# Two heads' probabilities side by side: six full transposes per block of attention instead of eight

### What is the reference?

```python
def attn_prompt(q, k, v, sink):
    ...
    kb = jnp.concatenate([kp[:, j:j + nc] for j in range(nkb)], axis=2)
    vb = jnp.concatenate([vp[:, j:j + nc] for j in range(nkb)], axis=2)
    ...
    s = jnp.einsum('bnqkgd,bnskd->bnkgqs', qc.astype(jnp.float32), kb.astype(jnp.float32)) * (HEAD_DIM ** -0.5)
    s = jnp.where(valid[None, :, None, None, None, :], s, NEG)
    p = sink_softmax(s, sink.reshape(N_KV_HEADS, GROUP)[:, :, None, None].astype(jnp.float32))
    o = jnp.einsum('bnkgqs,bnskd->bnqkgd', p.astype(vb.dtype), vb)
    return o.reshape(B, S, D_ATTN)
```

### What does the change do?

The two heads' probabilities of one unit are stored side by side, 2 x 192 = 384 columns, and transposed as three full squares: the first holds 128 keys of head 0, the third 128 keys of head 1, and the middle one the last 64 keys of head 0 above the first 64 keys of head 1. That makes six transposes in a block with 192 keys. The product with v of each head is then one matmul over 128 keys and one over 64 (partitions 0 to 63 for head 0, 64 to 127 for head 1). Where the tokens that a matmul needs don't lie on the partitions of vtok, they are read from a second copy of v, moved on by 64 tokens (vsh), which eight DMA transfers from SBUF to SBUF make, four for each pair of heads, issued from ScalarE's queue before block 0's loop and in block 17. The copy of the transposed probabilities by VectorE takes 768 columns, not 1024. The memsets of the zero columns ahead of attention go; one in each of the two sample blocks comes. Blocks 0, 1 and 16 keep four transposes.

```diff
--- before.py
+++ after.py
@@ -149,7 +149,7 @@
         q_sq = [by_token(sqsum[:, 0:4, :]), by_token(resid[:, 4:8, :])]
         k_sq = [merged[:, 0, :], merged[:, 1, :]]
         kG = [merged[:, 4, :], merged[:, 7, :]]
-        pt = sb("pt", [P, 2, 4 * P], F32, at_e + 6 * T * 4)
+        pt = sb("pt", [P, 6 * P], F32, at_e + 6 * T * 4)
         kout = sb("kout", [P, 2, WIN + DSEQ], F32, at_e + (5 * T * 4 + 31) // 32 * 32)
 
         w_raw, w_hi, w_lo = [], [], []
@@ -191,9 +191,8 @@
             assert at[0] <= end
             return t
         vtok = ta("vtok", [P, SEQ // P + 1, 2 * P])
-        prA = ta("prA", [P, 4, 2 * P])
-        prB = ta("prB", [P, 4, 2 * P])
-        prS = ta("prS", [P, 2, 2 * P])
+        pr = [ta(f"pr{i}", [P, 4 * 3 * CHUNK]) for i in range(2)]
+        vsh = ta("vsh", [P, NC // 2, 2, HD])
         kcs = ta("kcs", [P, 2, WIN])
         vcs = ta("vcs", [P, 2 * P])
         rq = ta("rq", [P, 2, 2, 2 * NC + 2])
@@ -245,7 +244,7 @@
         x_rhi, x_rlo = sem("x_hi_unscaled"), sem("x_lo_unscaled")
         h_scl, h_sqd = sem("heads_scaled"), sem("heads_squared")
         s_x = [sem(f"x_loaded{i}") for i in range(2 * len(CHUNKS))]
-        s_cache = sem("cache_loaded")
+        s_cache, s_vsh = sem("cache_loaded"), sem("shifted_v_copied")
         s_xres = [sem(f"residual_x_loaded{k}") for k in range(2)]
         s_wab = sem("lru_gate_weights_loaded")
         wx_loaded, wy_loaded = sem("wx_loaded"), sem("wy_loaded")
@@ -283,23 +282,22 @@
         def block_of(g):
             return divmod(g, NB)
 
-        def groups_of(b):
-
-            if b == NC:
-                return [(0, P, NC // 2), (P, P, None)]
-            if b < 2:
-                return [(0, CHUNK, 0)] if b == 0 else [(P, P, 0)]
-            m = (b - 2) // 2 if b % 2 == 0 else (b - 3) // 2
-            return [(0, P, m), (P, P, m + 1)]
-
-        def pr_of(b):
-            return prS if b == NC else (prA, prB)[b % 2]
-
         def keys_of(b):
 
             if b == NC:
                 return 2 * P - WIN - DSEQ, WIN + DSEQ
-            return (0, min(b + 1, 3) * CHUNK) if b % 2 == 0 else ((P, P) if b == 1 else (CHUNK, 3 * CHUNK))
+            n = min(b + 1, 3) * CHUNK
+            return 3 * CHUNK - n, n
+
+        def pr_of(g, e, u, at, n):
+
+            at += e * 2 * P if block_of(g)[1] == NC else (2 * u + e) * 3 * CHUNK
+            return pr[g % 2][:, at:at + n]
+
+        def shifted(e, chunk):
+
+            s = (chunk + 1) // 2
+            return vsh[:, s - 1 if e == 0 else s, e, :]
 
         def columns(b):
             return slice(SMP, T) if b == NC else slice(b * CHUNK, (b + 1) * CHUNK)
@@ -541,25 +539,48 @@
                 pe.wait_ge(a_nrm, g + 1)
                 if g:
                     pe.wait_ge(a_ev, g)
-                for i, (c0, kn, _) in enumerate(groups_of(b)):
-                    for v in range(2 * units_of(b)):
-                        last = nc.tensor.transpose(bank[6 + i][0:kn, v * P:v * P + P], pr_of(b)[:, v, c0:c0 + kn], ident)
+                if b == NC:
+                    for i in range(2):
+                        for e in range(2):
+                            last = nc.tensor.transpose(bank[6 + i][:, e * P:e * P + P], pr_of(g, e, 0, i * P, P), ident)
+                elif b < 2:
+                    at, n = keys_of(b)
+                    for e in range(2):
+                        for u in range(2):
+                            to = (2 * e + u) * P
+                            last = nc.tensor.transpose(bank[6][0:n, to:to + P], pr_of(g, e, u, at, n), ident)
+                else:
+                    for i, to in enumerate((0, 4, 2)):
+                        for u in range(2):
+                            out = bankpair[3].rearrange("p b n -> p (b n)")[:, (to + u) * P:(to + u + 1) * P]
+                            last = nc.tensor.transpose(out, pr_of(g, 0, u, i * P, P), ident)
                 last.then_inc(a_T, 1)
 
             def product(g):
 
                 a, b = block_of(g)
-                groups = groups_of(b)
                 pe.wait_ge(a_ev, g + 1)
                 if b == NC:
                     pe.wait_ge(s_cache, 32)
+                elif b > 1:
+                    pe.wait_ge(s_vsh, 64 * (a + 1))
                 n = units_of(b) * P
+
+                def times(e, v, rows, c0, first, last_):
+                    return nc.tensor.matmul(bank[3][64 * e:64 * e + 64, 0:n], v[rows, :], pt[rows, c0:c0 + n], start=first, stop=last_)
+
+                every, lower, upper = slice(0, P), slice(0, CHUNK), slice(CHUNK, P)
                 for e in range(2):
                     ch = slice(a * P + 64 * e, a * P + 64 * e + 64)
-                    for i, (_, kn, m) in enumerate(groups):
-                        v = vcs[0:kn, ch] if m is None else vtok[0:kn, m, ch]
-                        last = nc.tensor.matmul(bank[3][64 * e:64 * e + 64, 0:n], v, pt[0:kn, i, e * n:e * n + n],
-                                                start=(i == 0), stop=(i == len(groups) - 1))
+                    if b == NC:
+                        times(e, vtok[:, NC // 2, ch], every, e * P, True, False)
+                        last = times(e, vcs[:, ch], every, 2 * P + e * P, False, True)
+                    elif b < 2:
+                        last = times(e, vtok[:, 0, ch], slice(0, keys_of(b)[1]), e * 2 * P, True, True)
+                    else:
+                        two, one = ((b - 2, b), (b - 1, b - 2))[e]
+                        times(e, vtok[:, two // 2, ch] if two % 2 == 0 else shifted(e, two), every, e * 2 * P, True, False)
+                        last = times(e, vtok[:, one // 2, ch] if one % 2 == e else shifted(e, one), (lower, upper)[e], 4 * P, False, True)
                 last.then_inc(a_O, 1)
 
             def beside(s, p, n, ks):
@@ -893,7 +914,7 @@
                 sm, (at, keys), nu = small[g % 2], keys_of(b), 2 * units_of(b)
                 for v in range(nu):
                     e, u = (v // 2, v % 2) if nu == 4 else (v, 0)
-                    A(pr_of(b)[:, v, at:at + keys], bank[4 + e][:, u * 192:u * 192 + keys], ACT.Exp,
+                    A(pr_of(g, e, u, at, keys), bank[4 + e][:, u * 192:u * 192 + keys], ACT.Exp,
                       bias=sm[:, 1, v:v + 1], scale=rq[:, a, e, 2 * b + u:2 * b + u + 1], accum_out=sm[:, 4, v:v + 1])
                 act.wait_ge(a_sink, g + 1)
                 A(sm[:, 3, 0:nu], sm[:, 2, 0:nu], ACT.Exp).then_inc(a_exp, 1)
@@ -945,6 +966,17 @@
             for tt in range(6, 9):
                 v_out(tt)
 
+            def shift_v(a):
+
+                n = NC // 2
+                for e, (low, up) in enumerate(((slice(0, n), slice(0, n - 1)), (slice(1, n), slice(0, n)))):
+                    ch = slice(a * P + 64 * e, a * P + 64 * e + 64)
+                    act.dma_start(vsh[0:CHUNK, low, e, :], vtok[CHUNK:P, 0:low.stop - low.start, ch]).then_inc(s_vsh, 16)
+                    act.dma_start(vsh[CHUNK:P, up, e, :], vtok[0:CHUNK, 1 - e:up.stop + 1 - e, ch]).then_inc(s_vsh, 16)
+
+            act.wait_ge(v_free, 9)
+            shift_v(0)
+
             def fill_out(chunks):
                 for s, p, n in chunks:
                     if p < PAIR_G:
@@ -963,6 +995,8 @@
                     query_root(1)
                 if g:
                     att_hi(g - 1)
+                if g == NB:
+                    shift_v(1)
                 if g + 1 < BLOCKS:
                     exps(g + 1)
                 if g == 2:
@@ -1281,20 +1315,23 @@
                 dve.wait_ge(a_exp, g + 1)
                 link(D.tensor_tensor(sm[:, 5, 0:nu], sm[:, 4, 0:nu], sm[:, 3, 0:nu], ALU.add))
                 link(D.reciprocal(sm[:, 5, 0:nu], sm[:, 5, 0:nu]))
+                if b == NC:
+                    D.memset(pr[g % 2][:, 0:4 * P].rearrange("p (e n) -> p e n", e=2)[:, :, 0:at], 0.0)
                 for v in range(nu):
-                    last = D.tensor_scalar(pr_of(b)[:, v, at:at + keys], pr_of(b)[:, v, at:at + keys], sm[:, 5, v:v + 1], None, ALU.mult)
+                    e, u = (v // 2, v % 2) if nu == 4 else (v, 0)
+                    last = D.tensor_scalar(pr_of(g, e, u, at, keys), pr_of(g, e, u, at, keys), sm[:, 5, v:v + 1], None, ALU.mult)
                 last.then_inc(a_nrm, 1)
 
             def p_out(g):
                 b = block_of(g)[1]
-                groups, n = groups_of(b), 2 * units_of(b) * P
                 dve.wait_ge(a_T, g + 1)
-                if len(groups) > 1 and groups[1][1] == P:
-                    D.tensor_copy(pt[:, :, 0:n], bankpair[3][:, :, 0:n]).then_inc(a_ev, 1)
+                if b == NC:
+                    D.tensor_copy(pt[:, 0:4 * P].rearrange("p (i n) -> p i n", i=2), bankpair[3][:, :, 0:2 * P]).then_inc(a_ev, 1)
+                elif b < 2:
+                    n = keys_of(b)[1]
+                    D.tensor_copy(pt[0:n, 0:4 * P], bank[6][0:n, :]).then_inc(a_ev, 1)
                 else:
-                    for i, (_, kn, _) in enumerate(groups):
```

(6 more changed lines are left out.)

### Where does the old version spend its time?

How to read it: one execution, slowest core, us unless ns; L and a number is a source line. 1 busy time by engine, 2 the same in 40 slices (tenths; PEclk the granted TensorE clock), 3 DMA queues, 4 the chain that set the end, 5 groups by cost and what they waited for, 6 DMA issues and landing times.

```text
span 1813.4 us, 29834 instructions
## 1 busy us (share of the span) xinstructions
PE 1800.5 (99%) x11252; PEld 1751.6 (97%) x11252; DVE 838.4 (46%) x1580; ACT 561.4 (31%) x1109; POOL 499.2 (28%) x282
## 2 busy tenths in 40 slices
PE   9999999999999999999999999999999999999999
PEld 8998888899999999999999999999999999999999
DVE  7947757611257665112465555312555511555511
ACT  5535544400166775112133333100332200333300
POOL 3111111132232322333332333333222333333222
PEclk9989999999999999999999999999999999999999
DMA  4011000011111111111311111111111111111113
GB/s 162 28 38 32 24 25 24 24 50 47 47 38 52 40 38 50 44 39 45 143 46 47 43 39 45 47 46 47 46 46 46 41 40 46 46 46 46 46 46 121
DMA packets 28514, 89.21 MB, mean 49 GB/s; under 512 B 3472, under 2 KB 8496, under 8 KB 28464
## 3 DMA queue, kind: packets, MB, share of 16 engines
q1 hardware_dynamic: 25200, 82.52, 14.0%
q10 hardware_dynamic: 3264, 5.98, 0.9%
HBM read 83.74 MB, written 4.75 MB: 49 GB/s over the span
## 4 chain that ended last, share of the span: by engine, by line
PE 95%; DVE 2%; ACT 2%; issue 0%; DMA 0%; SPq 0%; ACTq 0%; DVEq 0%
PE banks L426 86%; PE banks L546 2%; PE banks L561 2%; PE banks L535 1%; PE banks L502 1%; PE banks L512 1%; PE banks L702 1%; PE banks L701 1%; DVE x_lo L1183 1%; DMA resid<-xT 0%; DVE x_lo L1168 0%; DVE resid L1176 0%; ACT prB L896 0%; DVE merged L1191 0%; DVE prB L1285 0%
## 5 line engine op out<-in xcount | busy, mean ns | idle before, releaser
L426 PE MATMUL banks<-x_hi,w_hi 128*128 128x354 f32 (+1 forms) x1752 | 579.4, 331 | 4.3 <-DVE x_lo L1168 2.9
L426 PE MATMUL banks<-x_lo,w_hi 128*128 128x354 f32 (+1 forms) x1752 | 570.0, 325 | 0.0
L426 PE MATMUL banks<-x_hi,w_lo 128*128 128x354 f32 (+1 forms) x1752 | 566.6, 323 | 0.0
L395 POOL TENSOR_SCALAR w_hi<-w_raw 128x1024 fp32r<-128x1024 f32 x137 | 156.7, 1144 | 1243.8 <-DMA w_raw<-W 1243.8
L426 PE MATMUL banks<-h_hi,w_lo 128*128 128x354 f32 (+1 forms) x1152 | 373.6, 324 | 0.0
L426 PE MATMUL banks<-h_lo,w_hi 128*128 128x354 f32 (+1 forms) x1152 | 373.4, 324 | 0.0
L426 PE MATMUL banks<-h_hi,w_hi 128*128 128x354 f32 (+1 forms) x1152 | 373.1, 324 | 0.0
L426 PEld LDWEIGHTS banks<-x_hi,w_hi 128*128 128x128 f32 x1752 | 331.5, 189 | 8.7 <-DVE x_lo L1168 2.9
L397 POOL TENSOR_TENSOR w_lo<-w_raw,w_hi 128x1024 fp32r<-128x1024 f32 x137 | 333.7, 2436 | 11.4
L426 PEld LDWEIGHTS banks<-x_lo,w_hi 128*128 128x128 f32 x1752 | 331.2, 189 | 2.9
L426 PEld LDWEIGHTS banks<-x_hi,w_lo 128*128 128x128 f32 x1752 | 331.0, 189 | 0.0
(11 more groups left out here) (215 smaller groups left out, 1815.2 us busy)
## 6 DMA issues: line engine op xcount, KB each, us to landing
w_raw<-W SPq DMA_DIRECT2D x139, 512.0 KB, 3.4
sqsum<-xT ACTq DMA_DIRECT2D x2, 2120.0 KB, 12.4
o_yT<-resid SPq DMA_DIRECT2D x8, 530.0 KB, 4.7
resid<-xT SPq DMA_DIRECT2D x4, 708.0 KB, 8.1
resid<-xT SPq DMA_DIRECT2D x2, 704.0 KB, 11.2
wabs<-wab ACTq DMA_DIRECT2D x8, 128.0 KB, 2.1
w_early<-W SPq DMA_DIRECT2D x1, 512.0 KB, 3.4
mat<-mats SPq DMA_DIRECT2D x1, 192.0 KB, 10.1
```

The lines of the kernel that those rows point to most:

```text
L395: nc.gpsimd.tensor_scalar(w_hi[s][:, :], w_raw[s][:, :], 1.0, 0.0, ALU.mult, ALU.add).then_inc(w_hi_done, 1)
L426: last = nc.tensor.matmul(out[:, 0:cn], w[s if wt is None else wt][:, k * P:(k + 1) * P], x[:, k, cc:cc + cn], start=(k == 0 and j == 0), ...
```

### What were the times without the change?

| | |
|---|---|
| time before, median of 3 runs | 1815.08 us (1810.08 to 1815.74) |
| the profiled execution: own time, span | 1815.17 us, 1813.4 us |
| TensorE matmul busy | 1800.5 us (99%) |
| VectorE, ScalarE, GpSimd busy | 838.4, 561.4, 499.2 us |
| mean granted TensorE clock | 0.993 |
| chain that ended last, share of TensorE | 95% |
| attention blocks in the trace | from about 136 us to 357 us |

### What was expected?

The prediction took TensorE's gapless work to bound the attention blocks. Fewer transposes save 7.8 us, the product costs nothing more, 0.8 us goes for the copies of v: 7.0 us gained, 1808.1 us, range 1803.5 to 1814.

### What happened to the run time?

The edit cost 1.7% of the run time.

The kernel got slower: 1846.07 us, median of 4 runs (1842.47 to 1850.0), against 1815.41 us before (median of 4). The ratio is 1.0174, 95% interval [1.015, 1.0197]. The profiled execution took 1850.0 us, with a span of 1848.2 us.

A forecast was written before the change was run, and what follows sets the result against it.

The forecast's parts named there:

- TensorE bounds attention, and what it does there counts in full: In the attention blocks TensorE never rests, so whatever is taken off its summed work comes off the kernel's end.
- Two transposes fewer save 7.8 us: In 28 blocks with 192 keys, two of eight transposes go: 25 x 0.256 + 3 x 0.475 = 7.8 us.
- The product keeps its cost when half of its matmuls have 64 rows: In the product with v, four matmuls of 256 columns remain; half having 64 rows should cost nothing, both showing 0.65 us.
- The copies of v cost about 0.8 us: ScalarE's four transfers in block 17 delay block 18's exponentials, then normalisation and transposes; 0.8 us off the gain.
- The strongest case against the forecast: Transfers holding ScalarE's queue over 1 us or landing late: TensorE waits at blocks 2, 18 to 21, 12 us; about 1820 us.

### Why was the prediction wrong?

The forecast was 1808.1 us, with a range of 1803.5 to 1814; 1846.07 us was measured.

**The main cause.** The product with v went from 1.02 to 2.30 us in each block with 192 keys, because matmuls over 128 rows and over 64 rows of the array follow one another by turns. That has two parts. With the two heads' products written to the same output partitions in the kernel before, and no change of the row count at all, the product took 1.87 us: 0.85 us is the lost overlap of the two heads, which had run side by side in the two column halves. The remaining 0.43 us fits three changes of the row count inside the product; one alone, with the changed kernel's product ordered by row count, was measured at 0.14 us (1.16 us, against 1.02 us with full rows). 0.85 + 3 x 0.14 = 1.27 of 1.28 us.

The Trainium skill, TensorEngine Tiling (Array Packing), Key Properties, says that different tiles can load weights and multiply in parallel, and that changing the tiling mode, not just the tile, drains the engine. The trace agrees with the first: pairs of matmuls of different tiles start within 10 ns of each other. The second is in line with the runs, where weight loads pause for 0.38 to 0.39 us at a change and one change costs 0.14 us.

**TensorE bounds attention, and what it does there counts in full: right.** It was busy 99% of the span before and after, and the time from the first to the last transposes of blocks with 192 keys grew by 30.8 us in the profiles, about as much as the kernel did by its medians (1846.07 - 1815.41 = 30.7 us).

**Two transposes fewer save 7.8 us: right in kind, a little too large.** Eight took 1.02 us and six 0.81, so two are worth 0.21 us, not 0.256. The prediction divided 1.02 by eight, but part of it comes once per group and does not shrink. The chain of the kernel before had this already, in blocks with four transposes:

```profile
260.52 0.58 PE banks L561 x4
261.10 0.59 PE banks L546 x4
```

Four at 0.59 us, six at 0.81 and eight at 1.02 make about 0.107 us each and 0.16 us per group. In the three blocks with the query sums the granted clock was lower (mean 0.83 from 218.6 to 248 us before, 0.81 from 231.9 to 267 us after), and the prediction took 0.475 us; there six took 1.47 against 1.90, 0.43 us. The sum is 25 x 0.21 + 3 x 0.43 = 6.5 us.

**The product keeps its cost when half of its matmuls have 64 rows: wrong, and the failed step.** It rested on blocks 0 and 1 of a head pair, where four instructions over 64 rows and four over 128 both took 0.65 us. Those rows are right: the row count has no price. But in each of those blocks all matmuls have one shape. The changed product alternates between two, and no product of the kernel before does. With the alternation taken out of the changed kernel by full rows (which mixes the heads' results, so it is no replacement), it took 1809.5 us, near the forecast of 1808.1 us; with the alternation put into the kernel before, it took 1849.2 us in one run.

**The rest of the sum.** The product costs 25 x 1.28 = 32.0 us, and 5.0 us in the three blocks at the lower clock (2.75, 3.91 and 2.81 us after against 1.36, 1.76 and 1.33 in the chain before). 37.0 - 6.5 + 0.8 = 31.3 us, against 30.7 measured.

**The copies of v cost about 0.8 us: right in size, by another path.** ScalarE's queue was held for 0.63 to 0.67 us by each of the four transfers in block 17, the first of the second pair of heads, and TensorE then waited 0.84 us once. The prediction had the delay reach TensorE by way of the normalisation and the transposes, with 1 us of slack. The wait came earlier, at the next scores (L533), which follow the exponentials. Before, the exponentials began 0.63 us after the start of the copy ahead of them in ScalarE (255.74 to 256.37 us) and ended 1.33 us ahead of the scores (258.34, 259.67 us); after, they began 2.75 us after the start of that copy (274.96 to 277.71 us). That is 2.12 us later, 0.8 more than the 1.33 us of room. The agreement with the 0.8 us of the prediction is in part luck: it rested also on 1.3 us of waits near block 19. Those are idle times of the weight loads, pauses of the usual 0.38 us included, and only one of the three is longer than such a pause (0.57 us before the transposes of block 19); TensorE's matmuls show no wait for the normalisation at all. The first matmuls of these transposes start 1.22 us after the product's (271.72, 272.94 us) instead of 1.02, so the wait cost 0.2 us:

```profile
271.72 1.09 PE L561 MATMUL banks<-pt,vtok 128*64 128x256 f32 x8
272.94 1.09 PE L546 MATMUL banks<-mat,prB 128*128 128x128 f32 x8
```

The strongest case against the forecast was built on this place, 12 us from late or slow transfers. The four transfers ahead of attention landed 2.7 to 2.8 us after their issue (medians), and TensorE never waited for one. The kernel did end slower, but not in that way.

**What the change is worth without its fault.** With the product ordered by row count, both heads over 128 rows and then both over 64, the kernel took 1815.8 us, ratio 0.9992 [0.9972, 1.0012]. The extra 0.14 us in each product (28 x 0.14 = 3.9 us) and the stall (0.8 us) take back most of the 6.5 us that the transposes give. The 1.8 us that is left agrees with attention in its profile, 198.8 against 200.6 us from the first to the last transposes of blocks with 192 keys, but is within the noise of the medians.

### What carries over to other kernels?

Look at the shape of each matmul in a trace (rows and columns of the array) and at the order of shapes, not only at their number and length. Matmuls of 64 columns that write to different output halves may be running side by side, as the two heads did here, and a neighbour of another row count parts them. Group matmuls by shape, and compare the distance of starts of a group (1.02 us for eight) with one tile alone (0.215 us each) to see whether there is an overlap to lose. A row that shows "the half costs the same" covers a mixture only if it was taken from a mixture.

### What did the runs show of the hardware?

In these traces matmuls on different column halves don't start in the order of the program. In the sample block of the kernel before, the program gives head 0's two matmuls (vtok, vcs) and then head 1's; the timeline has both heads' vtok first:

```profile
255.02 0.45 PE L561 MATMUL banks<-pt,vtok 128*64 128x128 f32 x4
255.29 0.40 PE L561 MATMUL banks<-pt,vcs 128*64 128x128 f32 x4
```

Whether TensorE or a step between the program and the chip puts them in this order was not looked into.

A group of two instructions of 256 columns takes as long (0.575 us) as a group of four that uses both column halves (0.58 us for the product of the first block of a head pair, in the chain). And a pause of 0.38 to 0.39 us in the weight loads stands at each change from the product's shape to another, before (once per block) as after (four times): "issue" as the cause of idle weight loads, repeated at each change of shape, was the sign to look for.
